# A decoder layer on one core: two scatter products moved, the expert bias multiplied in fp32 from 64 partitions, small tiles given other homes

## The chip, the cores and the metric

One NeuronCore of one Trainium2 chip runs the whole layer in one launch. The metric is the device time of that core in microseconds, the median of several runs. The engines are TensorE (PE in the rows; PEld is its weight load), VectorE (DVE), ScalarE (ACT), GpSimd (POOL) and SyncE (SP), which here only issues DMAs.

## What is computed

One layer of a decoder block for a batch of 1, 256 tokens and a model width of 1024, all in fp32. Two attention mixers work on one input projection, their outputs are merged and projected, and the residual is added. Then come two parts that this change touches:

```
logits = hf @ w_r + b_r                      # hf: normalised rows, 256 x 1024; 32 experts
top_val, top_idx = lax.top_k(logits, 4)      # each token goes to 4 experts
gu   = xe @ w1[e] + b1[e]                    # w_e1 1024 x 2048, b_e1 2048
gate = jnp.minimum(gu[:, :1024], 7.0)
lin  = jnp.clip(gu[:, 1024:], -7.0, 7.0)
act  = (lin + 1) * gate * jax.nn.sigmoid(1.702 * gate)
y    = act @ w2[e] + b2[e]                   # w_e2 1024 x 1024; weighted and summed over the 4 experts
x = x + moe
x = x + jax.nn.sigmoid(rmsnorm(x, g_ple) @ w_ple_gate) * (p @ w_ple)   # p 256 x 256
```

Only the chosen pairs of token and expert are wanted. The weights of all 32 experts are read once: 12.6 MB for each expert, 403 MB in all, of some 448 MB that the kernel moves.

## The kernel before

**Stages.** Up to about 197 us the mixers run. From there to about 255 us TensorE makes the branch products (line 1734), the output projection (`w_out`, line 1755) and, between its parts, transposes and the router; from 263 us on it visits the experts one after another, 0 to 31. After visit 4 there is a detour, `ple_pe`, for `p @ w_ple`. Visits 30 and 31 are interleaved in `last_pair`. Behind them come the last scatter (line 544), a norm, and the gate product with `w_ple_gate` (line 1846).

**One visit** (`visit`, line 494). `up_rows` begins with `bias_rows` (line 426): four products put the expert's row of `b_e1` into the two PSUM banks G and Lb, by a selector `sel` that has ones in the rows that belong to the expert. Then come 32 up products (line 459, two instructions each) from four pieces of `w_e1`: 128 rows of a gathered and transposed token tile `xeT`, 64 slots as columns, 512 columns of weights moving. A 64-column product fills one half of the array's columns, and neighbouring products take the two halves. Then `scatter_of` the visit before: the expert rows `oe` of that visit, weighted by `wST`, are added into the four PSUM banks that hold the residual (line 416, eight instructions on 64 rows). `weight_rows` transposes the next weights (line 474), `gather` makes the next visit's token tile (line 407), `act_rows` transposes the activation that DVE made meanwhile (line 480), and two `down_piece`s multiply by `w_e2` (line 490). ACT copies the result to `oe` (line 621). In visit 0 there is no visit before: its scatter adds the bias `b_e2`, whose 32 rows SP has loaded into `oe`. The residual itself enters those banks by four products with the identity, `take_x2` (line 383): two ahead of the first visit, and two, for the second half of the tokens, among the up pieces of visit 0.

**Bias in three parts.** `b_e1` lies in SBUF as 96 rows, 32 experts three times: the fp32 row is split into three bf16 numbers, the first rounded, the second the rounded remainder, the third what is left. DVE (lines 1365 and 1371) and ACT (line 1103) make the split while the output projection runs. The selector of 96 rows in bf16 then sums the three parts.

**The stream.** SP issues the loads in the order in which the visits use them. Ten slots of 2 MB hold pieces; a visit needs six (four of `w_e1`, two of `w_e2`). Piece number n goes to slot n modulo 10, as soon as the piece that was there is used up. Up to piece 17 and from 182 each piece is a transfer of its own (2 MB); between them two neighbours travel in one transfer of 4 MB, which is called here by its first, even number: transfer 20 waits until 12 pieces are used, transfer 40 until 32 are (`used` counts them on TensorE):

```python
                    last = n + (n in WHOLE)
                    sp.wait_ge(used, last - NS + 1)
```

Ahead of that, SP has loaded pieces 0 to 9 as their slots came free (0 to 3 and 8 first, then 4, 5, 9, 6, 7), then `w_ple` (1 MB, into the buffer `hT` of the transposed rows, after the first router product) and `p` (0.26 MB, after the router's sums), then piece 10 in two halves and the rows of `b_e2`.

**Homes of small tiles.** `oT`, the buffer of the attention's output, holds from the expert part on `gc`, `sg`, `lin` (the activation), `rank`, the fp32 `b_e1` and the remainders `xr` of the second half of the tokens; `hT` holds `w_ple` and later `p @ w_ple`.

Of the kernel before, what the change touches and what calls it, by code (L numbers as in the profile page):

```python
# [121 lines left out]
def block_kernel(nc, io, out):  # L122
    ctx = ExitStack()
    with ctx:
# [37 lines left out]
        def bm(ap, n):  # L162
# [20 lines left out]
        sel = m(SLOTS, parts=96, dt=BF16)  # L183
# [83 lines left out]
        parts_of_logits = [gat[:, 2048:2176], oT[:, 1024:1152]]  # L267
        pl = hT[:, :].rearrange("p (t d) -> p t d", t=TT)
# [34 lines left out]
        rt_ps, lg_ready, rt_exp, m_ready, rk_ps, wr_ready, wt_ready, hp_ready, b1_sub, b1_cast, ranks_taken, x2_taken, xr_ready, rr_ps, rr_copied, row_used, row_landed, dup_ready, h0_ready, oe_zero = (  # L303
            sem(n) for n in ("rt_ps", "lg_ready", "rt_exp", "m_ready", "rk_ps", "wr_ready", "wt_ready",
                             "hp_ready", "b1_sub", "b1_cast", "ranks_taken", "x2_taken", "xr_ready", "rr_ps", "rr_copied", "row_used", "row_landed", "dup_ready", "h0_ready", "oe_zero"))
# [79 lines left out]
        def expert_pe(te, a, finish=None):  # L385
# [25 lines left out]
            def scatter():  # L411

                for t in range(TT):
                    for n in range(2):
                        h = slice(n * SLOTS, (n + 1) * SLOTS)
                        l = mm(ps[4 + 2 * t + n][:, :], wST[h, t * P:(t + 1) * P], oe[h, :], start=False, stop=False, skip_group_check=True)  # L416
# [24 lines left out]
            def up_rows(it, where, start=False):  # L441
# [23 lines left out]
            def scatter_of(it):  # L465
# [3 lines left out]
                return scatter()  # L469
# [24 lines left out]
            def visit(it, where, start=False, second=False):  # L494
                up_rows(it, where, start)
                scatter_of(it - 1)
# [9 lines left out]
                for i in range(UP, PIECES):  # L506
                    down_piece(i, where)

            def last_pair(it, where):
# [14 lines left out]
                te.wait_ge(s["at_ready"], it + 2)  # L524
                for h in range(2):
# [1376 lines left out]
```

## Time and profile before

| what | value |
|---|---|
| device time, median of 3 runs | 1202.2 us (1201.91 to 1202.31) |
| the profiled execution | 1202.05 us, of which the span shown is 1200.0 us |
| TensorE busy | 1139.3 us, 95% of the span, granted clock 0.99 of full speed |
| DVE, ACT, POOL busy | 270.3, 175.5, 32.9 us |
| bytes moved | 448.31 MB, 374 GB/s in the mean |
| shares of the chain that ended last | PE 69%, DMA 29%, ACT 1% |
| DMA loads of expert weights, 4 MB each | 82, some 37 us from issue to landing in the median |

The profile is of one execution. An instruction of a matmul is pipelined: where several follow one another, the distance from start to start tells what each costs, and the busy time of a group reaches a little past the next one's start. A number in square brackets behind an instruction is the engine's idle time before it and what ended that. SPq rows are the issues of DMAs on SP's queue. A two-instruction fp32 product counts as x2.

### The profile page before, as it was taken

The numbers are of one execution on the slowest core, as the hardware profiler recorded it, in microseconds if no ns is written. First come the engines' busy times: TensorE is split into PE (matmuls) and PEld (weight loads), VectorE is DVE, ScalarE is ACT, GpSimd is POOL, SyncE is SP. The second block draws the span as 40 slices with busy tenths as digits, with TensorE's granted clock in tenths as the row PEclk, the third lists the DMA queues.
The fourth block names the chain that finished last, engine by engine and source line by source line (L and its number), as shares of the span: only waits on it lengthen the run. The fifth ranks groups of instructions, "written<-read, shape, count | busy, mean of one in ns | idle before, by whom it ended". The sixth has DMA issues, their size and how long they took to land.

```text
span 1200.0 us, 15290 instructions
## 1 busy us (share of the span) xinstructions
PE 1139.3 (95%) x6475; PEld 489.5 (41%) x6475; DVE 270.3 (23%) x758; ACT 175.5 (15%) x387; POOL 32.9 (3%) x43
## 2 busy tenths in 40 slices
PE   9999999999999899999999889898989989898998
PEld 6455555443334334333333333333333333333344
DVE  1575532261112012111111111121111111111122
ACT  1323553041111001000000000010000000000011
POOL 1212000000000000000000000000000000000000
PEclk9999999999999999999999999999999999999999
DMA  8945074989999999999999999999999999999991
GB/s 309 318 140 193 19 211 192 361 332 381 425 430 436 424 429 434 428 431 435 429 431 433 434 429 433 435 429 430 434 434 429 431 435 428 433 434 427 427 385 36
DMA packets 40758, 448.31 MB, mean 374 GB/s; under 512 B 7519, under 2 KB 10688, under 8 KB 26418
## 3 DMA queue, kind: packets, MB, share of 16 engines
q1 hardware_dynamic: 39134, 441.66, 88.3%
q0 software_dynamic: 1264, 5.27, 1.2%
q10 hardware_dynamic: 324, 0.86, 0.3%
q8 instruction: 27, 0.44, 0.2%
q14 instruction: 9, 0.07, 0.0%
HBM read 446.71 MB, written 4.22 MB: 376 GB/s over the span
## 4 chain that ended last, share of the span: by engine, by line
PE 69%; DMA 29%; ACT 1%; DVE 0%; issue 0%; DVEq 0%; POOL 0%; POOLq 0%
PE ps L459 22%; DMA ring<-in_w_e 16%; PE ps L490 13%; DMA wbuf<-in_w_e 13%; PE ps L1603 6%; PE ps L1696 5%; PE ps L416 4%; PE ps L407 3%; PE ps L1755 2%; PE ps L1846 2%; PE ps L1734 2%; ACT xres L619 1%; PE ps L480 1%; PE ps L1657 1%; PE ps L1687 1%; PE ps L1583 1%
## 5 line engine op out<-in xcount | busy, mean ns | idle before, releaser
L459 PE MATMUL ps<-ring,xres 128*64 128x512 f32 x1216 | 275.6, 608 | 18.1 <-DMA ring<-in_w_e 17.7
L459 PE MATMUL ps<-wbuf,xres 128*64 128x512 f32 x832 | 186.2, 602 | 11.0 <-DMA wbuf<-in_w_e 11.0
L682 DVE TENSOR_SCALAR oT<-ps 128x512 f32<-128x512 f32 x32 | 22.1, 692 | 680.1 <-PE ps L459 680.1
L459 PEld LDWEIGHTS ps<-ring,xres 128*64 128x64 f32 x1216 | 88.7, 140 | 193.0 <-issue 164.1
L490 PE MATMUL ps<-ring,xres 128*64 128x512 f32 x608 | 134.8, 595 | 12.8 <-ACT xres L619 12.5
L459 PEld LDWEIGHTS ps<-wbuf,xres 128*64 128x64 f32 x832 | 60.2, 138 | 129.4 <-issue 110.0
L490 PE MATMUL ps<-wbuf,xres 128*64 128x512 f32 x384 | 85.0, 595 | 8.1 <-ACT xres L619 8.1
L615 ACT ACTIVATE oT<-oT 128x512 f32<-128x512 f32 x30 | 18.9, 630 | 458.5 <-DVE oT L682 458.5
L490 PEld LDWEIGHTS ps<-ring,xres 128*64 128x64 f32 x608 | 42.2, 137 | 92.1 <-issue 80.4
L1603 PE MATMUL ps<-wbuf,hT 128*128 128x512 f32 (+1 forms) x192 | 78.1, 562 | 0.0
L416 PE MATMUL ps<-xres 64*128 64x512 f32 x256 | 63.6, 615 | 0.0
L1696 PE MATMUL ps<-wbuf,hT 128*128 128x512 f32 x128 | 58.8, 604 | 0.0
L407 PE MATMUL ps<-misc,gat 128*128 128x64 bf16 x1488 | 54.5, 197 | 0.0
L407 PEld LDWEIGHTS ps<-misc,gat 128*128 128x128 bf16 x1488 | 54.4, 117 | 0.0
L1603 PEld LDWEIGHTS ps<-wbuf,hT 128*128 128x128 f32 x192 | 35.8, 190 | 37.2 <-issue 35.7
L490 PEld LDWEIGHTS ps<-wbuf,xres 128*64 128x64 f32 x384 | 26.4, 137 | 58.4 <-issue 48.0
L621 ACT COPY xres<-ps 128x512 f32<-128x512 f32 x30 | 17.6, 586 | 216.0 <-PE ps L490 216.0
L416 PEld LDWEIGHTS ps<-xres 64*128 64x128 f32 x256 | 22.0, 186 | 40.6 <-issue 40.6
L1696 PEld LDWEIGHTS ps<-wbuf,hT 128*128 128x128 f32 x128 | 23.1, 189 | 26.1 <-issue 25.1
L657 DVE TENSOR_TENSOR xres<-ps,misc 128x512 f32<-128x512 f32 x31 | 21.4, 692 | 35.0 <-PE ps L407 35.0
L1755 PE MATMUL ps<-wbuf,hT 128*128 128x512 f32 x64 | 28.8, 596 | 0.0
L1846 PE MATMUL ps<-ring 128*128 128x512 f32 (+1 forms) x80 | 27.9, 508 | 0.0
(264 smaller groups left out, 759.0 us busy)
## 6 DMA issues: line engine op xcount, KB each, us to landing
ring<-in_w_e SPq DMA_DIRECT2D x50, 4096.0 KB, 37.4
wbuf<-in_w_e SPq DMA_DIRECT2D x32, 4096.0 KB, 37.3
ring<-in_w_e SPq DMA_DIRECT2D x15, 2048.0 KB, 25.7
wbuf<-in_w_e SPq DMA_DIRECT2D x12, 2048.0 KB, 12.9
wbuf<-in_w_in SPq DMA_DIRECT2D x9, 2048.0 KB, 12.4
wbuf<-in_w_out SPq DMA_DIRECT2D x2, 2048.0 KB, 7.7
ring<-in_w_ple_gate SPq DMA_DIRECT2D x2, 2048.0 KB, 42.7
rel_rows_repeated<-rel_rows POOLq DMA_DIRECT2D x1, 3072.0 KB, 17.1
```

Of the source, the lines that this page charges most:

```text
L407: l = mm(O[:, k * SLOTS:(k + 1) * SLOTS], hp[:, q, t, rows_of(k)], S[:, t, :], start=t == 0 and q == 0, stop=t == TT - 1 and q == 2)
L416: l = mm(ps[4 + 2 * t + n][:, :], wST[h, t * P:(t + 1) * P], oe[h, :], start=False, stop=False, skip_group_check=True)
L459: l = mm((G, Lb)[n // 2][(n % 2) * SLOTS:(n % 2 + 1) * SLOTS, :], xeT[:, k, :], dealt(slots[at][:, r * 2 * DFF:(r + 1) * 2 * DFF])[n], sta ...
L490: l = mm(O[n * SLOTS:(n + 1) * SLOTS, :], actT[:, r, h * SLOTS:(h + 1) * SLOTS], slots[at][:, r * DM + n * 512:r * DM + (n + 1) * 512], st ...
L615: nc.scalar.activation(sg, gc, ACT.Sigmoid, scale=ALPHA).then_inc(s["sig_ready"], 1)
L657: nc.vector.tensor_tensor(xeT, ps[2][:, :].rearrange("p (k c) -> p k c", k=KT), bc(gT[:, 16:24], SLOTS), ALU.mult).then_inc(s["xe_ready"], 1)
L682: d.tensor_scalar(gc, ps[0][:, :], LIMIT, None, ALU.min).then_inc(s["gc_ready"], 1)
L1603: l = mm(ps[2 * (c % 2) + t][:, 0:n], hTv[:, k, t * P:(t + 1) * P], wv[:, k, :], start=k == 0, stop=k == KT - 1)
L1696: l = mm(ps[t][:, :], hTv[:, k, t * P:(t + 1) * P], wbuf[:, WBUF[c] * 4096 + k * 512:WBUF[c] * 4096 + (k + 1) * 512], start=k == 0, stop=k ...
L1734: l = mm(ps[2 - 2 * (i % 2) + m_][:, :], oTv[:, m_, j, t * P:(t + 1) * P], (wa, wb)[m_][:, j, n:n + 512], start=j == 0, stop=j == 3)
L1755: l = mm(ps[(i + 2) % 4][:, :], hTv[:, k, t * P:(t + 1) * P], wo[i % 2][:, k, :], start=k == 0, stop=k == KT - 1)
L1846: l = mm(ps[4 + i % 4][:, 0:w_], x3T[:, k, t * P:(t + 1) * P], wple_g[k // 4][:, k % 4, n:n + w_], start=k == 0, stop=k == KT - 1)
```

## The change

- The bias: `b_e1` stays fp32, on 64 partitions (32 experts for the gate half of the columns, 32 for the linear half), loaded by two DMAs of 128 KB where three of 256 KB were. The split into bf16 parts is gone from DVE and ACT. `bias_rows` makes four fp32 products of 32 rows each, in another order, and `sel` is fp32 on 64 partitions. ACT issues the load after the last merged rows (`pr_used` 4) where it issued it after the last branch product.
- The first scatter: in visit 0 it moves from behind the up pieces to between the two down pieces, and reads its weights from a tile of its own, `wST_first`. The copy of x2 for one bank (`take_x2(te, 1, 0)`) moves from between the up pieces to where the scatter stood.
- The scatter of visit 30 moves from between the last two down pieces of visit 31 to ahead of both, ahead of the wait for the first of them.
- `w_ple` goes to `oT` and is issued right behind piece 9; `p` is issued behind piece 15.
- `gc`, `sg`, `lin`, `rank`, `sel` and a part of the logits live in `hT`; the remainders of the second half of the tokens use the same two PSUM banks as those of the first. The first `pick_expert` stands behind `square(3)`.

```diff
-        sel = m(SLOTS, parts=96, dt=BF16)
...
-        wple = hT[:, :].rearrange("p (k n) -> p k n", k=2)
+        wple = oT[:, :].rearrange("p (k n) -> p k n", k=2)
...
+        wST_first = misc[:, 569:569 + TT * P]
...
-        v = Take(oT)
+        v = Take(hT, 512)
         gc, sg, lin = v(512), v(512), v(512)
         act = lin
-        rank = v(TT, ROUNDS * NE + 1)
+        rank = hT[:, 0:512].rearrange("p (t n) -> p t n", t=TT)[:, :, 0:ROUNDS * NE + 1]
+        sel = hT[0:2 * NE, 448:448 + SLOTS]
...
-        b1p = gat[0:96, 3072:4096].bitcast(BF16)
-        b1f = oT[0:96, :]
+        b1q = gat[0:2 * NE, 3072:4096]
...
-        xr = [[ps[6][:, :], ps[7][:, :]], [oT[:, 0:512], oT[:, 512:1024]]]
+        xr = [ps[6][:, :], ps[7][:, :]]
...
+        def bias_of(c, h):
+            return b1q[c * NE:(c + 1) * NE, :].rearrange("p (f h r) -> p h f r", h=2, r=HALF_RUN2)[:, h]
...
                 te.wait_ge(s["sel_ready"], it + 1)
-                for n in range(4):
-                    mm((G, Lb)[n // 2][(n % 2) * SLOTS:(n % 2 + 1) * SLOTS, :], sel, dealt(b1p)[n], start=True, stop=False)
+                for h in range(2):
+                    for c in range(2):
+                        mm((G, Lb)[c][h * SLOTS:(h + 1) * SLOTS, :], sel[c * NE:(c + 1) * NE, :], bias_of(c, h), start=True, stop=False)
...
-                te.wait_ge(b1_cast, 2)
+                te.wait_ge(ld_b1, 32)
...
-                    if start and i == 2:
-                        take_x2(te, 1, 0)
...
+            def scatter_bias():
+                te.wait_ge(s["out_ready"], 1)
+                scatter(wST_first)
...
                 up_rows(it, where, start)
-                scatter_of(it - 1)
+                if start:
+                    take_x2(te, 1, 0)
+                    te.wait_ge(s["wst_ready"], 1)
+                else:
+                    scatter_of(it - 1)
                 weight_rows(it)
...
                     down_piece(i, where)
+                    if start and i == UP:
+                        scatter_bias()
...
                 te.wait_ge(s["at_ready"], it + 2)
+                scatter_of(it)
                 for h in range(2):
-                    if h == 1:
-                        scatter_of(it)
...
                 load_first(sp, 9)
+                sp.dma_start(wple, io["w_ple"][0].rearrange("(k p) n -> p k n", p=P)).then_inc(ld_ple, 16)
                 sp.wait_ge(wo_ps, 3)
                 load_first(sp, 6)
                 sp.wait_ge(wo_ps, 4)
                 load_first(sp, 7)
-                sp.wait_ge(rr_ps, 1)
-                sp.dma_start(wple, io["w_ple"][0].rearrange("(k p) n -> p k n", p=P)).then_inc(ld_ple, 16)
-                sp.wait_ge(rt_ps, 2)
-                sp.dma_start(pin, io["p"][0, 0].rearrange("(t p) d -> p t d", p=P)).then_inc(ld_ple, 16)
...
+                    if n == NS + PIECES - 1:
+                        sp.dma_start(pin, io["p"][0, 0].rearrange("(t p) d -> p t d", p=P)).then_inc(ld_ple, 16)
...
-                sc.wait_ge(pr_ps, 4)
-                for q in range(3):
-                    sc.dma_start(b1f[q * NE:(q + 1) * NE, :], io["b_e1"][0]).then_inc(ld_b1, 16)
+                sc.wait_ge(pr_used, 4)
+                for c in range(2):
+                    sc.dma_start(b1q[c * NE:(c + 1) * NE, :], io["b_e1"][0][:, c * DFF:(c + 1) * DFF]).then_inc(ld_b1, 16)
...
-                b1_part(0, slice(0, 2 * NE))
                 mid(0)
                 x_copy(2)
-                b1_part(1, slice(NE, 2 * NE))
...
-                b1_first()
-                b1_rest(0, slice(0, 2 * NE))
                 remainder(0, 0)
...
-                b1_rest(1, slice(NE, 2 * NE))
                 choose(0)
                 last_part(0, 0)
                 last_part(0, 1)
-                ve.wait_ge(b1_cast, 2)
                 rank_and_pick(0)
-                pick_expert(first["s"], slice(0, 1))
                 add(3)
                 square(3)
+                pick_expert(first["s"], slice(0, 1))
```

## Rows read from the trace of the kernel before

**Rows 1.** The page, part 2: GB/s moved, 40 slices of 30 us.

```profile
GB/s 309 318 140 193 19 211 192 361 332 381 425 430 436 424 429 434 428 431 435 429 431 433 434 429 433 435 429 430 434 434 429 431 435 428 433 434 427 427 385 36
```

**Rows 2.** The chain of waits: start us, us, what.

```profile
645.71 37.58 DMA ring<-in_w_e
1116.20 38.76 DMA ring<-in_w_e
```

**Rows 3.** Timeline of TensorE, visits 16, 17: start us, us, instructions, idle before.

```profile
712.47 8.78 PE L459 MATMUL ps<-ring,xres 128*64 128x512 f32 x32 [2.52 <-DMA ring<-in_w_e]
...
741.61 7.09 PE L459 MATMUL ps<-wbuf,xres 128*64 128x512 f32 x32 [0.76 <-DMA wbuf<-in_w_e]
```

**Rows 4.** Timeline of SP's issues, three windows.

```profile
288.80 0.33 SPq L356 DMA_DIRECT2D wbuf<-in_w_e  x1
...
318.63 0.33 SPq L366 DMA_DIRECT2D ring<-in_w_e  x1
...
415.36 0.33 SPq L366 DMA_DIRECT2D ring<-in_w_e  x1
```

**Rows 5.** Windows: us, busy by engine, granted clock, DMA share, GB/s.

```profile
245.00:250.00 5.00, 5.00 (x27) 2.20 (x26) 2.86 (x6) 2.33 (x3) 0.00 (x0) 1.00 0.87 315
255.00:256.00 1.00, 1.00 (x17) 0.41 (x16) 0.50 (x1) 0.00 (x0) 0.00 (x0) 1.00 0.00 0
289.00:291.00 2.00, 2.00 (x12) 0.72 (x10) 0.00 (x0) 0.00 (x0) 0.00 (x0) 1.00 0.66 139
319.00:321.00 2.00, 2.00 (x12) 0.59 (x10) 0.00 (x0) 1.50 (x2) 0.00 (x0) 1.00 0.86 262
```

**Rows 6.** Timeline of TensorE, from the first bias set to visit 2.

```profile
261.46 0.64 PE L430 MATMUL ps<-gat,misc 96*64 96x512 bf16 x4
...
263.40 7.09 PE L459 MATMUL ps<-ring,xres 128*64 128x512 f32 x32 [0.38 <-DVE xres L1454]
270.41 1.12 PE L383 MATMUL ps<-xres,misc 128*128 128x512 f32 x2
271.47 3.65 PE L459 MATMUL ps<-ring,xres 128*64 128x512 f32 x16
...
279.91 1.99 PE L416 MATMUL ps<-xres 64*128 64x512 f32 x8
281.83 0.44 PE L474 MATMUL ps<-misc,xres 128*128 128x128 f32 x2
...
283.70 0.73 PE L480 MATMUL ps<-misc,oT 128*128 128x128 f32 x4
285.11 7.09 PE L490 MATMUL ps<-wbuf,xres 128*64 128x512 f32 x32 [0.68 <-ACT xres L619]
292.02 0.63 PE L430 MATMUL ps<-gat,misc 96*64 96x512 bf16 x4
...
318.42 0.62 PE L430 MATMUL ps<-gat,misc 96*64 96x512 bf16 x4
318.87 1.03 PE L459 MATMUL ps<-ring,xres 128*64 128x512 f32 x4
```

**Rows 7.** Timeline of TensorE: output projection and router, before the visits.

```profile
224.87 7.03 PE L1755 MATMUL ps<-wbuf,hT 128*128 128x512 f32 x16
...
257.67 0.43 PE L1767 MATMUL ps<-gat,misc 128*32 128x128 f32 x8 [0.29 <-ACT gat L1076]
```

**Rows 8.** Timeline of DVE: the last step of visit 0's activation.

```profile
282.08 0.69 DVE L689 TENSOR_TENSOR oT<-oT 128x512 f32<-128x512 f32 x1
```

**Rows 9.** Timeline of the last three down pieces, and ACT's copy.

```profile
1150.11 3.65 PE L490 MATMUL ps<-ring,xres 128*64 128x512 f32 x16 [0.23 <-DMA ring<-in_w_e]
...
1153.81 0.59 ACT L645 COPY xres<-ps 128x512 f32<-128x512 f32 x1 [3.31 <-PE ps L490]
...
1155.09 3.67 PE L534 MATMUL ps<-ring,wbuf 128*64 128x256 f32 x32 [1.33 <-DMA ring<-in_w_e]
...
1160.61 3.67 PE L534 MATMUL ps<-ring,wbuf 128*64 128x256 f32 x32
```

More of the change, by code:

```diff
@@ L302, in block_kernel @@
             sem(n) for n in ("pr_ps", "pr_used", "wo_ps", "x2_ready"))
[L303 removed]
+        rt_ps, lg_ready, rt_exp, m_ready, rk_ps, wr_ready, wt_ready, hp_ready, ranks_taken, x2_taken, xr_ready, rr_ps, rr_copied, row_used, row_landed, dup_ready, h0_ready, oe_zero = (
             sem(n) for n in ("rt_ps", "lg_ready", "rt_exp", "m_ready", "rk_ps", "wr_ready", "wt_ready",
[L305 removed]
+                             "hp_ready", "ranks_taken", "x2_taken", "xr_ready", "rr_ps", "rr_copied", "row_used", "row_landed", "dup_ready", "h0_ready", "oe_zero"))
         dve_ch, pool_ch, act_ch = sem("dve_chain"), sem("pool_chain"), sem("act_chain")
@@ L409, in gather, with scatter @@
                 l.then_inc(s["xe_ps"], 1)
-            def scatter():
+            def scatter(weights):
                 for t in range(TT):
@@ L415, in scatter @@
                         h = slice(n * SLOTS, (n + 1) * SLOTS)
-                        l = mm(ps[4 + 2 * t + n][:, :], wST[h, t * P:(t + 1) * P], oe[h, :], start=False, stop=False, skip_group_check=True)
+                        l = mm(ps[4 + 2 * t + n][:, :], weights[h, t * P:(t + 1) * P], oe[h, :], start=False, stop=False, skip_group_check=True)
                 return l
@@ L468, in scatter_of @@
                 te.wait_ge(s["wst_ready"], it + 2)
-                return scatter()
+                return scatter(wST)
+            def scatter_bias():
+                te.wait_ge(s["out_ready"], 1)
+                scatter(wST_first)
             def weight_rows(it):
@@ L610, in expert_act @@
                 sc.wait_ge(s["wst_ps"], 1)
-                nc.scalar.copy(wST, ps[3][:, 0:TT * P]).then_inc(s["wst_ready"], 1)
+                nc.scalar.copy(wST_first, ps[3][:, 0:TT * P]).then_inc(s["wst_ready"], 1)
             def visit(it):
@@ L653, in pick_expert @@
         def pick_expert(s, e):
-            nc.vector.tensor_copy(sel, idmod[0:96, e].to_broadcast([96, SLOTS])).then_inc(s["sel_ready"], 1)
+            nc.vector.tensor_copy(sel, idmod[0:2 * NE, e].to_broadcast([2 * NE, SLOTS])).then_inc(s["sel_ready"], 1)
         def take_expert_rows(s):
@@ L1091, in mid @@
                         c = slice(n * 512, (n + 1) * 512)
-                        a.copy(hp[:, 1, t, c], xr[t][n]).then_inc(h0_ready, 1)
+                        a.copy(hp[:, 1, t, c], xr[n]).then_inc(h0_ready, 1)
                 for n in range(3):
                     merged_copy(n)
-                sc.wait_ge(pr_ps, 4)
-                for q in range(3):
-                    sc.dma_start(b1f[q * NE:(q + 1) * NE, :], io["b_e1"][0]).then_inc(ld_b1, 16)
+                sc.wait_ge(pr_used, 4)
+                for c in range(2):
+                    sc.dma_start(b1q[c * NE:(c + 1) * NE, :], io["b_e1"][0][:, c * DFF:(c + 1) * DFF]).then_inc(ld_b1, 16)
                 merged_copy(3)
-                def b1_part(i, rows):
-                    sc.wait_ge(b1_sub, i + 2)
-                    a.copy(b1p[rows], b1f[rows]).then_inc(b1_cast, 1)
                 x_copy(0)
@@ L1362, in _ @@
                 d.tensor_copy(tri_ones.rearrange("p a t -> p (a t)"), const_all[:, P:3 * P])
-                def b1_first():
-                    ve.wait_ge(ld_b1, 48)
-                    d.tensor_copy(b1p, b1f).then_inc(b1_sub, 1)
-                    ve.wait_ge(b1_sub, 1)
-                def b1_rest(i, rows):
-                    if i:
-                        ve.wait_ge(b1_cast, i)
-                    d.tensor_tensor(b1f[rows], b1f[rows], b1p[rows], ALU.subtract).then_inc(b1_sub, 1)
                 ve.wait_ge(ld_route, 32)
@@ L1396, in remainder @@
                     ve.wait_ge(h0_ready, 4 * t + n + 1)
-                    d.scalar_tensor_tensor(xr[t][n], x[:, t, c], rs[:, t:t + 1], hp[:, 0, t, c], ALU.mult, ALU.subtract).then_inc(xr_ready, 1)
+                    d.scalar_tensor_tensor(xr[n], x[:, t, c], rs[:, t:t + 1], hp[:, 0, t, c], ALU.mult, ALU.subtract).then_inc(xr_ready, 1)
                 def last_part(t, n):
@@ L1402, in last_part @@
                     ve.wait_ge(h0_ready, 4 * t + 2 + n + 1)
-                    d.tensor_tensor(hp[:, 2, t, c], xr[t][n], hp[:, 1, t, c], ALU.subtract).then_inc(hp_ready, 1)
+                    d.tensor_tensor(hp[:, 2, t, c], xr[n], hp[:, 1, t, c], ALU.subtract).then_inc(hp_ready, 1)
                 def copy_logit_parts(t):
```

4 lines of the change are left out of this document (2 added, 2 removed).

## Prediction

> **What bounds the kernel now.** I read the page's 40 slices first [rows 1]: from the eleventh slice (300 us) on the DMA queues move 424 to 436 GB/s, some 431 in the mean, in every slice but the last two. Then the chain of waits [rows 2]: from 645 us on its long pieces are landings of expert weights, 37 to 39 us each, so in the second half the end is set by the weight stream and not by TensorE. The PE timeline there [rows 3] gives the stream's pace: the waits of visits 16 and 17 end at 712.47 and 741.61, 29.14 us a visit, or 9.71 us for each of a visit's three 4 MB transfers. TensorE alone does a visit in 26.40 us (first bias product at 292.02, the next at 318.42 [rows 6]). So TensorE gets ahead and the queue grows, once it has stopped running dry. The end of the kernel is therefore the last moment at which the stream ran dry, plus the bytes behind it, plus the tail.
>
> When is that moment? In the 1 us stretch at 255 nothing moves, and in 289 to 291 only 139 GB/s [rows 5]. The last clear dip is 319 to 321 with 262 GB/s: transfer 20 is issued at 318.63 [rows 4], as it waits for the last down piece of visit 1. From issue to full rate: transfer 14 is issued at 288.80 into a dry queue; by 291 the two dry microseconds have moved as much as 0.65 us at 431 GB/s would, and the stretches behind run at full rate, so 291 - 0.65 - 288.80 = 1.55 us. Transfer 20 thus flows from 320.2. Ten transfers (20 to 38) take 97.1 us, to 417.3. Transfer 40 waits for the second half of visit 5's first up pieces and is issued at 415.36, behind the detour for the input embedding after visit 4; it could flow from 416.9. So here, at 416, the queue is only 0.4 us from running dry a second time. Anything that delays TensorE between 263 and 415 by more than that delays the whole stream.
>
> **The change part by part.**
>
> *The bias products* (line 430). Before: four bf16 products, 96 rows by 64 columns. After: four fp32 ones, 32 rows by 64. A bf16 set costs 0.45 us in its place (318.42 to 318.87 [rows 6]): 0.43 of streaming, two column halves at a time, since it has the tile shape of its neighbours. fp32 is two instructions for each product, each 0.43 us for 512 columns (7.03 us for 16 [rows 7]). Eight of them are 3.41 us one after another, 1.71 in pairs, 0.85 if all four tiles run at once. Two at a time is sure: the scatter's eight, on two row halves, take 1.92 us (279.91 to 281.83 [rows 6]), 1.71 and a change of 0.21. Four at a time is seen across four column groups: the router's eight of 128 columns take 0.43 us [rows 7], 0.21 of streaming where one after another would be 0.85. Two row groups by two column halves is in no row; I take four at a time, as the new order gives each of the four its own corner, and keep pairs as the upper end.
>
> To this comes the change of tile shape. Between up pieces (128 rows by 64) stands one product of another shape, the copy of x2: 32 instructions at 0.2147 us (6.87) take 7.01 until it starts (0.14), and it takes 1.06 where 0.85 is streaming (0.21) [rows 6]. I take 0.35 for a 32-row set between 128-row neighbours, with 0 as the lower end. So a visit grows by 0.85 + 0.35 - 0.45 = 0.75 us (0.40 without the shape; 1.61 in pairs). Behind the bias stand all up products of the visit, in order, and nothing covers it while TensorE sets the pace. The Trainium skill, "TensorEngine Tiling (Array Packing)", Key Properties, says that a change of tiling mode drains TensorE, and its list of configurations has 32 rows by 64 apart from 128 by 64; by it the sum holds the 0.35, and without it the time would be the 1203.8 of the second rival below.
>
> *The first bias set* stands between products of other shapes already: 0.64 us at 261.46 [rows 6], 0.43 of it streaming. It becomes 1.06: +0.43 on the way to the first up product. TensorE is busy with the x2 copies until then, so that DVE's few tenths saved (remainders in PSUM) start nothing earlier.
>
> *The b_e1 split that goes*: on DVE and ACT beside the output projection. TensorE is busy 5.00 of 5.00 us in 245 to 250 [rows 5], the middle of it, so the split was hidden and its going gains nothing; next late is the same projection. The load falls from 0.79 to 0.26 MB, 1.2 us of stream, but ahead of the dry stretch at 255: nothing. It now waits for the last merged rows instead of the last branch product, and is first needed at 261; ACT's transposed copies behind that wait follow the merged rows anyway.
>
> *w_ple and p*: w_ple's 1 MB moves ahead of the loads of slots 6 and 7, which visit 1 needs first; the stretch at 255 is dry in either order, and SP waits for nothing more than before (two waits go). p (0.26 MB, 0.6 us) goes behind transfer 15, ahead of the dip at 319, which absorbs it. 0; with that cover gone, 0.6.
>
> *Visit 0*: one x2 copy leaves the up pieces (1.06 and 0.14, so -1.20) and stands behind them, where the scatter stood. From the up products' end to the down pieces were 5.20 us (279.91 to 285.11). Now TensorE has the copy, 1.06, and the 1.87 of transposes and gather (281.83 to 283.70); DVE's last step of the activation ends 2.86 after the up products [rows 8]; both come to some 2.9, and 1.41 from there to the down pieces: 4.34, so -0.86. The scatter between the down pieces costs 1.92 and a re-entry of 0.15: +2.07. Sum 0.0, by 0.4 either way. The scatter at 279.91 started without idle time, so what it waits for (the loaded bias rows, the copied weights) is there before; at its new place it is so again.
>
> *The tail*: the second last piece's products start at 1155.09 after a wait of 1.33; then scatter, then the last piece at 1160.61 [rows 9]. With the scatter ahead it has to await ACT's copy (ends 1154.40), so it runs 1154.5 to 1156.4, and 3.67 twice end at 1163.7 (the last piece lands half of 9.71 after the one before it, at 1159.9, in time), where they ended at 1164.3: -0.55. Against it, visits 30 and 31 bring 1.5 us of bias, and the piece before waited only 0.23: +0.7, unless the 32 instructions after visit 29's wait take 7.09 again and not 8.78 [rows 3], as the wait gets shorter. I take 0 between -0.55 and +0.7.
>
> **The sum.** The end of visit 1 comes 0.43 + 0.0 + 0.75 = 1.18 later, and with it the stream. Transfer 40 is issued later by 1.18 and the bias sets of visits 2 to 5: 3 x 0.75 and 0.60 (visit 5 comes out of an idle stretch, the shape change there partly hidden), 4.03 in all; less the cover of 0.4, the stream is 3.6 late from 416 on. Every later visit adds 29.14 - 27.15 = 2.0 us of cover, so nothing dries up after it. Profiled execution (1202.05, a span of 1200.0 and 2.05 around it) + 3.6 + 0 = 1205.7. The median of the runs is 0.15 above that execution, inside their spread of 0.4, and I leave it.
>
> **The rivals.**
> *Pairs.* The four tiles run two at a time: 1.61 a visit, 1.28 for the first. At transfer 40: 1.28 + 5 x 1.61 - 0.4 = 8.9, tail +0.7: 1211.7. For it: no row shows both directions at once. Against it: each direction works in its rows. The skill, "TensorE: Matmul & The Clock Gate", Part 3, says that row and column tiles compose, with a span of about one product's; by it this rival falls.
> *Shape change free, or the cover at 416 larger.* With 0.40 a visit: 0.43 + 5 x 0.40 - 0.4 = 2.0, tail -0.3: 1203.8. With a cover of over 2.9 us only the shift of 1.18 at visit 1 is left, 1203.2. For it: the stretches at 416 show no dip. Against it: the count of transfers.
> *Not slower: the bias hides.* If the four tiles stream while the neighbours' last and first products still run, so that a set costs no more than the 0.45 of before, then nothing is late at 319 or 416, the 0.4 covers the first set, and the tail's -0.55 counts: 1201.5. It decides below some 0.1 us a visit. For it: bf16 sets show 0.02 us beyond streaming. Against it: 0.85 us of fp32 streaming is twice the 0.43.
> That edits don't do what they say I see no room for: the dead work is gone from the text.
>
> **How the numbers follow.** Forecast 1205.7, 0.45, its own range 1204.0 to 1207.0; pairs 0.18; free shape or more cover 0.19; hidden bias 0.10; 0.08 for a gain that I see no place for. A difference under 0.2% (2.4 us, 1199.8 to 1204.6) can't be told from none here. Slower: the forecast's part above 1204.6 (0.41), pairs, and a little of the rest, 0.61; same: 0.30; faster: 0.09. The range goes from the hidden bias's edge, 1201.9, to 1211.5, near the pairs' end.
>
> **What would show it.** The distance from line 430's first product to the next up product: 1.2 us (four at a time), 0.85 without the shape change, 2.1 in pairs. Visit to visit 27.15 in the stretch from 292 to 397. The first up product at 263.8; the down pieces of visit 0 at 283.5 (285.11 + 0.43 - 1.20 - 0.86). At 416 to 420 a dry stretch of 2 to 3 us in the DMA columns: if the bias is 0.75 longer and no dip is there, the cover was larger and the step fails. The wait before the second last piece gone, and the scatter ahead of it.

## The result: 1213.9 us, and the profile after

The changed kernel takes 1213.9 us in the median of 4 runs (1211.7 to 1214.9), the kernel before 1202.2 on the same chip: a ratio of 1.0095, interval 1.0083 to 1.0108. The forecast was 1205.7 with a range to 1211.5. The direction held; the loss is 11.7 us where 3.6 were forecast, and 8 us of it have no term in the sum. Times of the profile below are those of the execution of 1214.9 us, with a span of 1212.8, 12.8 more than before.

The page of the changed kernel, parts 1 to 4 (the line of 40 slices answers to [rows 1]):

```profile
PE 1160.8 (96%) x6603; PEld 486.4 (40%) x6603; DVE 264.5 (22%) x755; ACT 171.9 (14%) x385; POOL 32.0 (3%) x43
...
GB/s 323 298 139 207 10 201 217 406 259 400 394 433 431 393 432 430 430 431 429 431 430 429 430 431 432 431 431 428 432 431 431 429 429 429 431 432 426 427 322 36
...
q8 instruction: 64, 1.05, 0.4%
```

The first line counts 6603 matmuls and as many weight loads, 128 of each more than before: four for each of 32 visits. The fourteenth slice (394 to 424 us) has fallen to 393 GB/s: that is the dry stretch that the forecast put there. Behind it the queues move nearly as much as before: 430 GB/s in the mean from the fifteenth slice to the thirty-eighth, where it was 431. The third line has changed most. Queue 8 carries instructions. In the kernel before the same line of the page read:

```profile
q8 instruction: 27, 0.44, 0.2%
```

So 37 packets of 16 KB came on top. Where do they fall? The table of the DMA queues between 530 and 1100 us, in the changed kernel, has this row for queue 8; in the kernel before it has none in this stretch, as all its 27 lie before 530 and after 1100:

```profile
q8 instruction: 36, 0.59, 0.4%
```

This is TensorE's code: the packets follow the count of its instructions (below). Its loop runs visits 5 to 29, five visits in each of five turns. In the kernel before, the loop's code was fetched in the first turn and then stayed in the engine's instruction store; in the changed kernel it is fetched again in every turn. The waits of TensorE from 530 to 1110 us (us in total, times, longest) show the jumps back:

```profile
PE ps L435 <- issue: 9.5, 4, 2.7
PE ps L462 <- DMA wbuf<-in_w_e: 7.8, 4, 2.9
PE ps L462 <- DMA ring<-in_w_e: 3.6, 2, 1.8
```

Line 435 is the bias set that begins a visit. Four times it waits for nothing that the profile shows, once at each jump. The kernel before has no such row there. One of the four in the timeline of TensorE (start us, us, instructions, idle before):

```profile
680.67 7.09 PE L498 MATMUL ps<-ring,xres 128*64 128x512 f32 x32 [0.68 <-ACT xres L632]
690.43 1.09 PE L435 MATMUL ps<-gat,hT 32*64 32x512 f32 x8 [2.67 <-issue]
691.44 15.65 PE L462 MATMUL ps<-ring,xres 128*64 128x512 f32 x64
```

TensorE has a cushion there (a visit takes it 27.1 us, the stream 29.1) and waits less for landings in turn (11.4 us for weights in this stretch, 28.7 before), so these stalls are not the loss itself. The loss stands in the landings. The rows that answer to [rows 3], in visits 27, 28 and 29 of the changed kernel:

```profile
1043.15 7.09 PE L462 MATMUL ps<-wbuf,xres 128*64 128x512 f32 x32 [1.74 <-DMA wbuf<-in_w_e]
...
1072.28 7.09 PE L462 MATMUL ps<-ring,xres 128*64 128x512 f32 x32 [1.80 <-DMA ring<-in_w_e]
...
1102.53 10.10 PE L462 MATMUL ps<-wbuf,xres 128*64 128x512 f32 x32 [2.93 <-DMA wbuf<-in_w_e]
```

In the kernel before the last of these was:

```profile
1091.27 8.78 PE L459 MATMUL ps<-wbuf,xres 128*64 128x512 f32 x32 [2.52 <-DMA wbuf<-in_w_e]
```

A transfer signals sixteen times, and TensorE starts with the last. The trace has all sixteen times for this transfer (first landing, then each one's distance to it, in us):

```
before    1087.94   0.0 0.0 0.1 0.2 0.3 0.5 0.6 1.5 1.7 1.7 1.9 2.0 2.1 3.1 3.1 3.3
changed   1093.09   0.0 0.0 0.1 0.3 0.3 0.4 0.6 0.8 7.7 7.8 7.8 7.8 8.0 8.2 8.3 9.4
```

This splits the loss without a rest. The first landing is 5.15 us later: the stream. The spread has grown from 3.3 to 9.4 us: 6.1 more. From TensorE's start at 1102.53 to the end are 110.27 us where there were 108.73: 1.5 of tail. Together 12.8. Half of the loss is that eight of the sixteen landings come 7 us behind the other eight.

### The profile page after: what moved, and what is told of

Read it like the earlier page. It is cut to its first block, busy times and chain, and to the rows that moved or that the text cites. A ratio compares the mean times of both kernels' runs of the same rounds, so it can differ in the third digit from the quotient of the medians.

```text
span 1212.8 us, 15508 instructions
## 1 busy us (share of the span) xinstructions
PE 1160.8 (96%) x6603; PEld 486.4 (40%) x6603; DVE 264.5 (22%) x755; ACT 171.9 (14%) x385; POOL 32.0 (3%) x43
## 4 chain that ended last, share of the span: by engine, by line
PE 63%; DMA 13%; ACT 1%; issue 1%; DVE 0%; DVEq 0%
PE ps L462 31%; PE ps L498 16%; DMA wbuf<-in_w_e 13%; PE ps L420 4%; PE ps L411 4%; PE ps L1838 2%; PE ps L435 2%; PE ps L488 1%; ACT xres L632 1%; PE ps L482 1%; PE ps L605 1%; PE ps L547 1%; PE ps L387 0%; PE ps L1827 0%; PE ps L557 0%
## 5 line engine op out<-in xcount | busy, mean ns | idle before, releaser
L695 DVE TENSOR_SCALAR hT<-ps 128x512 f32<-128x512 f32 x32 | 22.1, 691 | 695.8 <-PE ps L462 695.8
L628 ACT ACTIVATE hT<-hT 128x512 f32<-128x512 f32 x30 | 18.9, 630 | 470.5 <-DVE hT L695 470.5
L435 PE MATMUL ps<-gat,hT 32*64 32x512 f32 x256 | 35.7, 627 | 11.5 <-issue 9.5
```

Source lines behind the costliest of these rows:

```text
L435: mm((G, Lb)[c][h * SLOTS:(h + 1) * SLOTS, :], sel[c * NE:(c + 1) * NE, :], bias_of(c, h), start=True, stop=False)
L628: nc.scalar.activation(sg, gc, ACT.Sigmoid, scale=ALPHA).then_inc(s["sig_ready"], 1)
L695: d.tensor_scalar(gc, ps[0][:, :], LIMIT, None, ALU.min).then_inc(s["gc_ready"], 1)
```

## The experiments

Theory A: the loop's code no longer stays in the store, and its fetches make some DMA engines late. Theory B: the fetches are hidden behind TensorE's cushion; fp32 bias and a lower clock make the loss. Theory C: the moved loads, scatters and tiles cost it.

Nothing in theory A depends on the arithmetic: it is a matter of how long the loop is and where its code lies. I counted TensorE's instructions in the program's order (an fp32 product is two matmuls and two weight loads, a bf16 one is one of each). The loop is 1651 long before and 1691 after (five fp32 bias sets have 40 more), and it ends at instruction 5792 before and 5872 after, as visits 0 to 4 grew by 40 too. In the trace of the kernel before, the first packet of queue 8 comes when 174 instructions have started and the 22nd at 5558: one for each 256 in the mean, with 169 to 321 between two of them. So I take the code to lie in blocks of 256, and a shift of the loop can turn the effect on or off.

**The loop moved on, waits where TensorE idles** (waits that are long satisfied, ahead of the loop):

```
+ def pad(n):
+     for _ in range(n):
+         te.wait_ge(ld_consts, 16)
...
  act_rows(it, T)
+ if isinstance(it, int):
+     pad(24)
  te.wait_ge(s["at_ready"], it + 1)
...
  ple_pe(te)
+ pad(66)
```

(24 more stand in the input embedding's gap and 30 at the start. The trace counts 120 instructions more for these 240 waits: two make one.)

> The changed kernel with some 120 more TensorE instructions ahead of the loop of visits 5 to 29: waits that are long satisfied, in places where TensorE idles anyway (0.68 us a visit before the transposed activation's copy, 1.67 us behind the detour for the input embedding). The loop's body has the same 1691 instructions, but begins past the next multiple of 256. Theory A (the loop's code no longer stays in TensorE's instruction store; the fetches, and the uneven load that they put on the sixteen DMA engines, are what came on top of the forecast): no packets of queue 8 between some 530 and 1115 us, the sixteen landings of a transfer some 3.3 us apart to the end instead of up to 9.9, and 1208.5 us (1202.05 + 4.9 of stream at transfer 44 + 1.6 of tail; 1207 if visit 5's up products come back to 13.9 us). Rival B (the fetches are hidden behind TensorE's cushion; fp32 bias and the lower clock make the whole loss): 1213.9 as the changed kernel, within 1. Rival C (the moved loads, scatters and tiles cost it): 1213.9 too.

1207.4 us (ratio to before 1.0043, 1.0026 to 1.0060), 28 packets on queue 8. The same longer body, lying 120 instructions further on, stays. Theory B and theory C both said 1213.9. The waits cost a little themselves: visit 5 began 2.6 us later than in the changed kernel. Its up products took 15.65 us here too.

**The kernel before, moved on by 69.** The same edit on the kernel before, with 10 and 64 waits in place of 24 and 66 and none at the start, so that its loop ends at 5861.

> The kernel before with some 70 such waits ahead of the loop, in the same idle places: the loop's body has its 1651 instructions, but now ends past a multiple of 256 that it stayed short of by some 14. No arithmetic is changed. Theory A: queue 8 moves some 37 packets of 16 KB more, through the whole loop; 0.6 MB are 1.4 us of stream at 431 GB/s, and the last landing of a transfer comes some 4 us later against the middle one: 1207.5 us (1206 to 1209). Rivals B and C: 1202.2, within 0.7.

1211.0 us (1.0071, 1.0055 to 1.0088), 64 packets. The kernel before, with no arithmetic changed, loses 8.9 us by where its loop lies; 1.6 of this are the waits' own (visit 5 began 1.67 later, and the first landing of a transfer is 1.65 later at 429 us, before any refetch, and 1.67 in visit 29), so 7.3 for the fetches. That is more than the 5.4 expected: I had put the last landing 4 us later, and its spread grew to 10.1, by 6.8. The table of the DMA queues, 560 to 1100 us, of this run:

```profile
q1 hardware_dynamic: 7960, 231.77, 99.9%
q8 instruction: 32, 0.52, 0.4%
```

**The changed kernel's loop written out.**

```
- with te.Fori(PLE_AFTER // ROUND, PAIR // ROUND) as g:
+ for g in range(PLE_AFTER // ROUND, PAIR // ROUND):
      for j in range(ROUND):
          visit(g * ROUND + j, lambda i: place(g, j, i))
```

> The changed kernel with TensorE's loop over visits 5 to 29 written out, so that its instructions run straight through: about as many packets of queue 8 as the loop that doesn't stay (some 52 against 64), but no jump back and no group of three fetches in quick succession. Theory A in the form that the groups of fetches at the jumps make single DMA engines late: landings 3 to 4 us apart, 1209 to 1210 (1208.5 and the bytes). Theory A in the form that every fetch does: landings up to 8 us apart and 1212 to 1214. Rival B: 1213.9, within 1.

1210.4 us (1.0067, 1.0050 to 1.0083), 54 packets, no jump and no wait "issue" at a bias set. The forms of theory A were to be told apart, and the answer lies between: the time is near the first, but the landings spread by 8.8 us with a gap of 4.1 after the eighth, as the second said. Part of what makes the time smaller than the second form's is visit 5: its up products take 13.95 us here and 15.65 in the changed kernel (below). So straight fetches do it too; the jumps add to their number and to TensorE's waits.

**The bias in bf16, all else of the change kept.** The products read the upper halves of the fp32 words, so the lower 16 bits of `b_e1` are left out, and the loop is 1651 instructions long again.

```
- sel = hT[0:2 * NE, 448:448 + SLOTS]
+ sel = hT[0:2 * NE, 448:448 + SLOTS // 2].bitcast(BF16)
...
- b1q[c * NE:(c + 1) * NE, :].rearrange("p (f h r) -> p h f r", h=2, r=HALF_RUN2)[:, h]
+ b1q[c * NE:(c + 1) * NE, :].bitcast(BF16).rearrange("p (f h r w) -> p w h f r", h=2, r=HALF_RUN2, w=2)[:, 1, h]
```

> The changed kernel with the bias products in bf16 (they read the upper halves of b_e1's fp32 words in place, so the lower 16 bits of b_e1 are left out): four products on 32 rows by 64 columns, one pass each, all other edits of the change kept, and the loop's body at 1651 instructions as before the change. If the other edits cost nothing (forecast, theories A and B): a visit of 26.3 to 26.6 us on TensorE, no dip or one under 1 us at 418, 1201.5 to 1203.5. Rival C (the moved loads, scatters and tiles cost it): over 1206. The distance from the first bias product to the first up product gives the shape change apart from fp32: 0.45 to 0.6 with it (0.21 of streaming), 0.2 to 0.3 without.

1202.0 us (1.0001, 0.9991 to 1.0011). Theory C falls: the moved loads, the scatters and the tiles together cost nothing beyond the interval's 1.3 us. Its timeline gives the set without fp32:

```profile
292.36 0.42 PE L435 MATMUL ps<-gat,hT 32*64 32x512 bf16 x4
292.71 7.09 PE L462 MATMUL ps<-wbuf,xres 128*64 128x512 f32 x32
...
318.81 0.42 PE L435 MATMUL ps<-gat,hT 32*64 32x512 bf16 x4
```

0.35 us from the bias to the up products, which is neither of the two lengths expected: 0.21 of streaming and 0.14 for the change of shape. A visit takes 26.45, where it took 26.40 before the change.

**The loop moved on, waits beside running products.** The same 120 instructions, at no cost to TensorE:

```
  if start and k == 0:
      l.then_inc(row_used, 1)
+ if a is first and isinstance(it, int) and it < PLE_AFTER and r < HALF_RUN - 1:
+     for _ in range(13):
+         te.wait_ge(ld_consts, 16)
```

> The changed kernel with 120 more TensorE instructions (waits long satisfied) among the up products of visits 0 to 4, where each stands beside a running product: the loop's body of 1691 begins past the next multiple of 256 as in the run with waits in the idle places, but TensorE should lose nothing on the way (there visit 5 began 2.6 us later than in the changed kernel). Theory A: no packets of queue 8 between some 535 and 1115 us, 1205.0 to 1206.0 (1207.4 less the 1.8 us by which that run's transfer 44 started later than the changed kernel's); 1204 if visit 5's up products take 13.9 and not 15.65 us. Rival B: 1213.9.

1205.5 us (1.0027, 1.0017 to 1.0036), 29 packets. This is the change with the refetches taken away, and the forecast's 1205.7 is its time. First landing in visit 29: 1091.59, so the stream is 3.65 us late (3.6 in the forecast). The rest of the agreement is luck: the spread of the landings, which the forecast had no term for, is 1.0 us larger than before, and the tail, which it put at 0, 1.0 shorter (107.76 for 108.73, as the up products behind the last wait take 7.09 and not 8.78). Against the changed kernel's 1213.9 the shift is worth 8.4 us, of which 1.5 are first landings that are late from visit 5 on, ahead of any refetch. In the profiled run visit 5 starts where it did in the changed kernel, but does not slow down. The changed kernel's rows first, then this run's:

```profile
411.17 1.09 PE L435 MATMUL ps<-gat,hT 32*64 32x512 f32 x8 [1.67 <-DVE oT L618]
412.19 15.65 PE L462 MATMUL ps<-ring,xres 128*64 128x512 f32 x64
```

```profile
411.22 1.09 PE L435 MATMUL ps<-gat,hT 32*64 32x512 f32 x8 [1.67 <-DVE oT L621]
412.24 13.95 PE L462 MATMUL ps<-ring,xres 128*64 128x512 f32 x64
```

**The idle time ahead of visit 5 taken away**, in the changed kernel, its code left where it was: the four products of the input embedding run in another order and into other banks, so that the two banks that the bias needs are copied out during the last two products.

```
- t, n = i // 2, (i % 2) * 512
+ t, n = i % 2, i // 2 * 512
...
- sc.wait_ge(pl_ps, 5)
- for i in (0, 2):
-     nc.scalar.copy(pl[:, i // 2, 0:512], ps[(0, 3)[i // 2]][:, :]).then_inc(pl_ev, 1)
+ sc.wait_ge(pl_ps, 3)
+ for t in range(TT):
+     nc.scalar.copy(pl[:, t, 0:512], ps[t][:, :]).then_inc(pl_ev, 1)
...
```

(DVE's two copies follow the new order, and TensorE's wait for them moves behind the scatter of visit 5.)

> The changed kernel (its loop's code at its old place, not staying in the store) with the four products of the input embedding in another order and in other banks, so that the two banks that visit 5's bias needs are copied out while the last two products run: the 1.67 us of idle TensorE ahead of visit 5 goes. In the runs so far transfer 44 followed TensorE's arrival at visit 5 one to one. If the lower clock of visit 5's up products (15.65 for 13.9 us) follows from that idle time: 3.4 us earlier, 1210.5. If the clock falls all the same: 1212.2. If the stream at 416 isn't set by TensorE: 1213.9.

1210.9 us (1.0075, 1.0060 to 1.0090), 64 packets: the first expectation. Its visit 5:

```profile
409.40 1.09 PE L435 MATMUL ps<-gat,hT 32*64 32x512 f32 x8
410.42 13.95 PE L462 MATMUL ps<-ring,xres 128*64 128x512 f32 x64
```

**The same order in the kernel before, alone and with the tail's scatter.**

> The kernel before with the same new order of the four products: TensorE reaches visit 5 some 1.67 us earlier. If the stream is at no cover there (theory of one to one): earlier by what is left to the dry moment before it, 417.7 against 319.8 + 97.1 = 416.9, so -0.8: 1201.3. If the dry moment at 319 doesn't bind, -1.67: 1200.4. If there was cover (0.4 us in the forecast), -0.3 at most: 1201.8.

1202.0 us (1.0000, 0.9991 to 1.0009): 1200.4 missed; the time is nearest to the third case, and the interval leaves 1201.3 open. Transfer 40 was issued at 413.50 in place of 415.36 [rows 4], 1.86 us earlier, and the first landing in visit 29 came 0.24 earlier. So the kernel before was not short of cover at 416, or by no more than this; how late its stream is was settled at the dry moment at 319.

> The same with the change's one edit of the tail: the scatter of visit 30 ahead of both last pieces. Forecast -0.55 for it by the tail's rows: 1200.7 where the new order alone gives 1201.3. If the last piece's landing sets the end, no difference.

1201.5 us (0.9993, 0.9984 to 1.0002). It is 0.53 below the run without the scatter moved, the forecast's 0.55 (the level is 0.8 above 1200.7, as the run that it builds on was 0.7 above its 1201.3), but not to be told from the kernel before. No kernel of this study beats it measurably.

**Where the store's edge is.** Two small shifts of the kernel before, with waits beside running products.

> The kernel before with 20 more TensorE instructions (satisfied waits beside running products) ahead of the loop. One packet of queue 8 came for each 253 to 256 instructions executed, the first at 174, so a page would end at 174 + 22 x 256 = 5806; the kernel before's loop ends at 5792, here at 5812. Theory A with this count: the code no longer stays, some 37 packets more, 1209 to 1210 (before + the 7.3 us that the run with 70 waits showed apart from its waits' own delay of 1.6). If the store keeps more than the count says (the run with 70 waits ended at 5861), or rival B: 1202.0.

> The same with 8 instructions, so that the loop ends at 5800, 6 short of the counted end of the page: 1202.0 and no packets of queue 8 between 530 and 1110 us, if the count is good to 6 instructions; 1209 with some 37 packets more if the sequencer asks for the next page earlier.

1202.3 us with 28 packets for 20 instructions (1.0001, 0.9991 to 1.0010), 1202.6 in a single run with 27 packets for 8. The loop that ends at 5812 stays, the one that ends at 5861 does not. My count of 5806 was early, and "each 253 to 256" holds only for the mean: with 169 to 321 instructions between two packets, their times do not fix the edge to 20 instructions. The kernel before was between 20 and 69 instructions from losing 7 us; the change moves the loop's end by 80.

**The changed kernel once more.**

> The changed kernel once more, unchanged, for its profile: visit 5's up products took 15.65 us in its first profile and 13.95 in the kernel with 120 waits more, with the same 1.67 us idle ahead of them and the same bias set. If that lower clock belongs to this kernel: 15.65 again and about 1214; if it comes and goes: 13.95 and 1211.5 to 1212.5.

1215.2 us in a single run, 15.65 us again in visit 5, 64 packets. The lower clock there stands in both profiles of this kernel.

**Both mends together**: the loop moved on beside running products, and the new order of the four products.

> The changed kernel with the 120 waits beside running products and the new order of the input embedding's four products: TensorE reaches visit 5 some 1.8 us earlier. If the forecast's sum is right that transfer 40, at 416, sets how late the stream is (3.6 us, of which 1.2 from visit 1): 1203.7 (1205.5 - 1.8). If the dry moment at 319 alone sets it: 1205.5.

1203.9 us (1.0016, 1.0007 to 1.0026). The first landing in visit 29 is at 1090.24, 1.35 us before that of the run with the old order: with the fp32 sets in the way, transfer 40 does set how late the stream is, as the forecast had it. Beside the changed kernel with the new order alone, this run is the cleanest measure of the refetches: same arithmetic, same order, full clock in visit 5 in both, first landings 0.1 us apart, 1210.9 against 1203.9: 7.0 us.

The runs side by side (packets of queue 8; the transfer of visit 29: first landing, spread of the sixteen, the ninth's distance to the eighth; us):

```
                                   median   packets  first     spread  gap
before                             1202.1   27       1087.94   3.3     0.2
before, +20                        1202.3   28       1088.20   3.4     0.1
changed, bias in bf16              1202.0   27       1088.46   3.0     0.0
changed, moved in idle places      1207.4   28       1095.80   2.0     0.1
changed, moved beside products     1205.5   29       1091.59   4.3     0.1
the same, new order                1203.9   29       1090.24   2.7     0.3
changed, written out               1210.4   54       1091.15   8.8     4.1
before, +69                        1211.0   64       1089.61   10.1    6.8
changed, new order                 1210.9   64       1090.14   9.2     5.5
changed                            1213.9   64       1093.09   9.4     6.9
```

With up to 29 packets the sixteen landings lie within 4.3 us, and the ninth comes at most 0.3 us behind the eighth (1.1 in the kernel before with the new order, not in the table). With 54 or 64 they are in two groups of eight each time. How the spread grows ties it to the fetches. At five transfers, one in each turn of the loop (first landings near 545, 682, 818, 954 and 1090 us), it is:

```
before                             3.3   3.3   3.3   3.3   3.3
changed, moved beside products     4.3   4.3   4.3   4.3   4.3
before, +69                        3.8   5.4   7.0   8.5  10.1
changed                            2.2   3.7   5.3   6.8   9.4
```

Without packets it stays to 0.02 us; with some 9 packets a turn it grows by 1.5 to 1.6 us a turn, by 2.6 in the changed kernel's last. The first landings keep their pace all the same: 543.90 us from the first of these transfers to the last in the changed kernel, 543.92 before. No row says which DMA engine moved which packet, so that eight engines of sixteen do TensorE's fetches is read from the groups, not shown. By it, 37 packets are 4.6 on each of the eight, and the gap's growth of 6.7 us makes 1.45 us a packet (estimate from these rows).

## Why the forecast was wrong, point by point

*The bias set.* Right in kind: four tiles run at once. The rows that answer to [rows 6]:

```profile
261.42 1.09 PE L435 MATMUL ps<-gat,hT 32*64 32x512 f32 x8
...
263.80 10.52 PE L462 MATMUL ps<-ring,xres 128*64 128x512 f32 x48 [0.38 <-DVE xres L1446]
...
283.51 3.65 PE L498 MATMUL ps<-wbuf,xres 128*64 128x512 f32 x16 [0.68 <-ACT xres L632]
287.10 1.99 PE L420 MATMUL ps<-xres,misc 64*128 64x512 f32 x8
289.01 3.65 PE L498 MATMUL ps<-wbuf,xres 128*64 128x512 f32 x16
292.60 1.09 PE L435 MATMUL ps<-gat,hT 32*64 32x512 f32 x8
293.62 7.09 PE L462 MATMUL ps<-wbuf,xres 128*64 128x512 f32 x32
...
312.69 7.09 PE L498 MATMUL ps<-ring,xres 128*64 128x512 f32 x32 [0.68 <-ACT xres L632]
319.70 1.09 PE L435 MATMUL ps<-gat,hT 32*64 32x512 f32 x8
```

In visit 1 the up products start 1.02 us behind the set's first product (forecast 1.2), and from the first of 32 down products to the next set are 7.01 us (6.91 in [rows 6]). From set to set are 27.10 us, 0.70 more than before (0.75). The term that was a little too large is the change of shape: 0.17 behind the set's 0.85 of streaming and 0.10 ahead of the set, together 0.27 for 0.35. The Trainium skill, "TensorEngine Tiling (Array Packing)", Key Properties, has a change of mode drain TensorE; the trace agrees in kind, with 0.14 us behind a bf16 set and 0.17 behind an fp32 one; by the measured 0.27 the shape is worth its place in the sum.

*Visit 0.* The first up product at 263.80 and the down pieces at 283.51 stand where they were forecast, the scatter between the down pieces too. The end of visit 1 shows at the issue of transfer 20, forecast 1.18 later than in [rows 4]; transfer 40 was to be 4.03 later:

```profile
319.81 0.33 SPq L366 DMA_DIRECT2D ring<-in_w_e  x1
...
421.01 0.33 SPq L366 DMA_DIRECT2D ring<-in_w_e  x1
```

The first is 1.18 later, as forecast, the second 5.65. That the first fits to the hundredth is luck: visit 0 came out 0.58 longer (292.60 for 292.02) where 0.43 was forecast, and visit 1, up to its last down product, 0.60 for 0.75.

*Visit 5.* The missing 1.6 us stand in its up products, 15.65 where the runs at full clock have 13.95. The windows of the changed kernel (us, busy by engine, granted clock, DMA share, GB/s), which answer to [rows 5]:

```profile
412.00:414.00 2.00, 2.00 (x10) 0.59 (x8) 0.00 (x0) 0.00 (x0) 0.00 (x0) 0.58 0.91 393
...
418.00:420.00 2.00, 2.00 (x12) 0.63 (x10) 0.00 (x0) 0.00 (x0) 0.00 (x0) 1.00 0.54 229
420.00:422.00 2.00, 2.00 (x12) 0.66 (x10) 0.00 (x0) 0.00 (x0) 0.00 (x0) 1.00 0.37 107
422.00:424.00 2.00, 2.00 (x12) 0.72 (x10) 0.00 (x0) 0.00 (x0) 0.00 (x0) 1.00 0.94 295
```

At 412 the granted clock is 0.58, most of it at the lower level of 1.2 GHz, after 1.67 us of idle TensorE; at 418 to 424 is the dry stretch of the forecast, longer by what the clock cost. The sum had this idle time at no cost, as the kernel before runs at full clock behind it. Without the idle time the clock stayed up. Why it also stayed up in the run with waits beside products and in the one with the bias in bf16, with the same 1.67 us ahead, and not in the run with waits in idle places, is open.

*The stream from 416 on.* 3.6 us in the forecast; 5.15 in the changed kernel, 3.65 where the clock did not fall. The cover of 0.4 us fits this: transfer 40 was issued 5.65 us later in the changed kernel and 4.01 in the run with waits beside products, and the first landings near 430 us came 5.23 and 3.64 later. The run with the new order in the kernel before agrees: with cover there, an earlier transfer 40 is worth next to nothing (0.24 us).

*The step that failed* is the rule that the sum rests on, "The end of the kernel is therefore the last moment at which the stream ran dry, plus the bytes behind it, plus the tail", and with it "Every later visit adds 29.14 - 27.15 = 2.0 us of cover, so nothing dries up after it". I took the stream's pace behind 416 as given, 29.14 us a visit, because nothing in the diff touches it, and so put any later loss at nothing. TensorE did gain on the stream, nothing did dry up, and the first landings did keep their pace; the last landings, for which TensorE waits, did not. The change made its loop 40 instructions longer and moved the loop on by 40, the code stopped staying in the store, and the fetches put eight of sixteen landings late: the spread is 6.1 us larger at the end. The other 1.5 us that the stream lost beyond the forecast are the clock in visit 5, a wait put at no cost. No rival had the fetches; the range's upper end was made from pairs of tiles. The profile of before could have told: 5 packets of queue 8 between 430 and 530 us, and then none to 1100, say that the loop lives from the store; I read the row for its bytes alone, and did not ask what eight more instructions a visit do to it.

The Trainium skill, "Runtime: NRT & Kernel Launch", Instruction fetch mechanics, states that code is refilled in blocks of 256 instructions, that TensorE's store holds 2048, and that the cost of crossing a block is mostly hidden. The traces agree on the block (one packet for 256 instructions in the mean). On the cost they differ: TensorE's own waits are covered, but in a stage that lives from the DMA queues 35 to 37 fetches more cost 7.0 us (1210.9 against 1203.9) to 7.3 us (the kernel before, +69), and the measurement decides. The section also says that kernels prefer to unroll where they can; here the loop written out took 1210.4 us and the loop that stays in the store 1205.5.

*The tail.* Forecast 0, between -0.55 and +0.7; it is +1.5. The wait before the second last piece went, as forecast, and so did the others:

```profile
1163.67 3.65 PE L498 MATMUL ps<-ring,xres 128*64 128x512 f32 x16
1168.06 1.99 PE L420 MATMUL ps<-xres 64*128 64x512 f32 x8 [0.73 <-issue]
1169.98 7.13 PE L547 MATMUL ps<-ring,wbuf 128*64 128x256 f32 x64
```

These answer to [rows 9]: with the weights there before TensorE (none of its waits behind 1102.53 is for a DMA), it sets the last 110 us. The up products behind visit 29's wait of 2.93 us take 10.10 us (8.78 before) at the lower clock:

```profile
1102.00:1104.00 2.00, 1.47 (x4) 0.53 (x6) 0.00 (x0) 0.00 (x0) 0.00 (x0) 0.50 0.99 426
1104.00:1106.00 2.00, 2.00 (x7) 0.48 (x5) 0.00 (x0) 0.00 (x0) 0.00 (x0) 0.50 1.03 442
```

That is 1.3, and two fp32 sets are another 1.3; the waits that went and the scatter's place gave 1.1 back. The forecast held 7.09 us behind that wait possible, as it would get shorter; here it got longer, and in the run with waits beside products, where it is 1.81, they did take 7.09. The scatter's place alone is worth 0.53, by the two medians above.

*The rivals.* Pairs gave 1211.7, nearest to the measured time, but for a reason that is shown false: a set takes 1.02 us, not 2.1. The free shape (0.27 us measured) and the hidden bias (0.70 a visit) are false too.

## What to carry to other kernels

Before an edit adds instructions to a loop of TensorE, or ahead of it, look for the instruction queue in the profile: a loop that shows no packets in its later turns lives from the store, and whether it still does is decided by its length and by where its first instruction lies. If the packets come back, shift the loop with waits that stand beside running products (here 120 instructions of them gave 8.4 us back, some 7 of it for the fetches) before looking for a cost in the arithmetic. And where landings set the pace, read all signals of a transfer and not the queue's GB/s: the queue moved its 430 GB/s while half of a transfer's landings came 7 us late.

## What the runs showed of the hardware that I had not expected

- A loop of 1651 or 1691 TensorE instructions stays in the store or not by its place: it stayed when it lay from 4141 to 5792, from 4161 to 5812 and from 4301 to 5992, and not from 4181 to 5872 or from 4210 to 5861. Where it does not stay, each turn fetches some 9 packets of 16 KB (36 in four turns) and not the one or two that are over. In blocks of 256 instructions such a loop touches seven or eight, by its place; all five places fit a store that keeps seven and not eight, if a block begins some 180 to 205 instructions behind a multiple of 256 (an estimate, worked out from the five places; no run shows the blocks themselves).
- At the jump back TensorE idles for 1.8 to 2.7 us, and the up products behind it take up to 15.65 us in place of 13.95 (granted clock 0.55 in 692 to 694).
- Fetches of TensorE's code leave eight of a transfer's sixteen landings 4 to 7 us behind the other eight, and it adds up, by some 1.5 us a turn, while the queues move 426 to 432 GB/s.
- A set of four fp32 products on 32 rows by 64 columns, one in each corner, takes 1.02 us, 0.85 of it streaming: row groups and column halves run side by side.
